# Row transposes of a fused encoder layer: from TensorE and a VectorE copy to transposing DMA

**Trace summary.** One profiled execution on the slowest core, in us unless ns is written; L12 is line 12 of the kernel. 1 busy time (PEld: TensorE's weight loads), 2 busy tenths in 40 slices (PEclk: granted clock), 3 DMA queues, 4 the chain that ended last, 5 costly groups with the idle time before them and its releaser, 6 DMA issues.

```text
span 905.2 us, 15847 instructions; the slowest of 8 cores (897.3 to 905.2 us)
## 1 busy us (share of the span) xinstructions
PE 790.6 (87%) x4876; PEld 454.7 (50%) x4918; DVE 576.4 (64%) x1011; ACT 533.4 (59%) x972; POOL 216.7 (24%) x288
## 2 busy tenths in 40 slices
PE   2478589579669778889999999999999999999995
PEld 1344244234234444556666644457777777754442
DVE  3477669768877877678888811128788778841111
ACT  1578859858858989756776721136666666632111
POOL 4100000000010013335555410104444444420100
PEclk9998899799999999989999999999999999999998
DMA  9981140453318227658888573333443443303333
GB/s 166 211 197 48 45 125 16 91 142 106 94 31 179 59 36 167 136 114 127 131 132 133 94 190 55 50 56 59 71 66 54 69 71 59 61 8 47 49 58 58
DMA packets 33331, 82.84 MB, mean 92 GB/s; under 512 B 13856, under 2 KB 14304, under 8 KB 32352
## 3 DMA queue, kind: packets, MB, share of 16 engines
q0 software_dynamic: 16656, 55.91, 38.5%
q1 hardware_dynamic: 16592, 25.91, 8.8%
HBM read 99.27 MB, written 20.62 MB: 132 GB/s over the span
## 4 chain that ended last, share of the span: by engine, by line
PE 69%; ACT 9%; DMA 8%; issue 6%; DVE 6%; POOL 1%; ACTq 0%; DVEq 0%; SPq 0%; POOLq 0%
PE ps L957 34%; PE ps L991 19%; PE ps L690 5%; PE ps L610 5%; DMA sb_r<-w_in 4%; PE ps L961 2%; DMA vns<-sb_arena 2%; DMA h<-sb_hn2T 2%; DVE sb_arena L1650 1%; PE ps L952 1%; ACT sb_arena L1066 1%; ACT sb_arena L1072 1%; DVE sb_arena L1944 1%; PE ps L621 1%; ACT sb_xio L1119 1%
## 5 line engine op out<-in xcount | busy, mean ns | idle before, releaser
L957 PE MATMUL ps<-sb_hn2T,sb_xio 128*128 128x343 bf16 (+1 forms) x2304 | 357.2, 312 | 7.9 <-DVE sb_arena L1944 5.9
L1944 DVE SCALAR_TENSOR_TENSOR sb_arena<-ps,sb_cst,sb_arena 128x341 f32<-128x341 f32 (+2 forms) x576 | 305.5, 590 | 61.0 <-ACT sb_arena L1400 60.6
L957 PEld LDWEIGHTS ps<-sb_hn2T,sb_xio 128*128 128x128 bf16 x2304 | 223.5, 99 | 119.9 <-issue 10.2
L1400 ACT ACTIVATE sb_arena<-ps,sb_cst 128x341 f32<-128x341 f32 (+2 forms) x288 | 187.1, 654 | 117.9 <-PE ps L957 46.3
L488 POOL TENSOR_TENSOR sb_arena<-sb_arena 128x342 bf16<-128x342 f32 x144 | 131.5, 914 | 234.7 <-ACT sb_arena L1381 179.6
L991 PE MATMUL ps<-sb_r,sb_arena 128*128 128x512 bf16 x799 | 175.2, 379 | 0.9
L991 PEld LDWEIGHTS ps<-sb_r,sb_arena 128*128 128x128 bf16 x816 | 79.8, 98 | 95.9
L1970 DVE SCALAR_TENSOR_TENSOR sb_bc<-ps,sb_smf,sb_bc 128x1024 f32<-128x1024 f32 x17 | 21.8, 1284 | 155.4 <-ACT sb_smf L1427 155.4
L610 PE MATMUL ps<-sb_arena,sb_r 128*128 128x512 bf16 (+1 forms) x469 | 97.1, 361 | 9.8 <-DMA sb_r<-w_in 3.6
L1422 ACT ACTIVATE sb_xio<-ps 128x1024 bf16<-128x1024 f32 x17 | 17.4, 1024 | 142.8 <-PE ps L991 142.8
L690 PE MATMUL ps<-sb_r,sb_arena 128*128 128x512 bf16 x265 | 65.6, 401 | 15.2 <-DVE sb_xio L1658 7.6
(11 more groups left out here) (125 smaller groups left out, 664.1 us busy)
## 6 DMA issues: line engine op xcount, KB each, us to landing
sb_xio<-w_up POOLq DMA_DIRECT2D x48, 512.0 KB, 6.1
sb_xio<-x SPq DMA_DIRECT2D x17, 512.0 KB, 6.5
sb_xio<-x POOLq DMA_DIRECT2D x17, 512.0 KB, 5.6
y<-sb_xio SPq DMA_DIRECT2D x17, 512.0 KB, 3.5
y<-sb_bc POOLq DMA_DIRECT2D x17, 512.0 KB, 5.4
sb_r<-w_down POOLq DMA_DIRECT2D x12, 512.0 KB, 7.0
sb_r<-w_in POOLq DMA_DIRECT2D x4, 1024.0 KB, 22.8
h<-sb_hn2T SPq DMA_DIRECT2D x9, 256.0 KB, 3.8
```

What stands on the lines that cost most here:

```text
L957: m = pe.matmul(bk[:, 0:n + 2], lhsT=wup[j % 3][:, kt, hb * 128:(hb + 1) * 128], rhs=hn2T[:, kt, t0:t0 + n + 2], start=(kt == 0), stop=(kt ...
L1400: act.activation(out=acc[:, 0:nq], in_=B[BANK[u] + i][:, 0:nq], func=AF.Identity, scale=C("wcf", 1, cc * 3), bias=C("bcf", 1, cc)).then_in ...
L1944: dve.scalar_tensor_tensor(out=acc[:, 0:nq], in0=bk[:, tap:tap + nq], scalar=C("wcf", 1, cc * 3 + tap), in1=acc[:, 0:nq], op0=ALU.mult, op ...
```

**Old kernel.**

| what | value |
|---|---|
| median of 3 runs | 908.95 us |
| the profiled execution's own time | 906.31 us |
| its span (slowest core) | 905.2 us |
| TensorE matmul busy | 790.6 us (87%) |
| VectorE busy | 576.4 us (64%) |
| ScalarE busy | 533.4 us (59%) |
| GpSimd busy | 216.7 us (24%) |
| chain that ended last, TensorE's share | 69% |
| chain that ended last, DMA's share | 8% |
| chain that ended last, VectorE's share | 6% |

**Computes.**

```python
hn = rmsnorm(x, g_pre1)                 # rows x 1024
z = hn @ w_in                           # 1024 x 2048: gate | xa | u | v
xa_c, new_conv = causal_dwconv(xa, conv_prev, w_conv_a, b_conv_a)
h, h_last = rg_lru(xa_c, h0, w_r, b_r, w_i, b_i, lam, reset_first)
ya = rmsnorm(h * jax.nn.gelu(gate_a), g_out_a)
vn = layernorm(v, g_v, b_v)
yb = rmsnorm(spatial_gate(u, vn, w_s, b_s), g_out_b)
mix = jnp.concatenate([ya, yb], axis=-1) @ w_o
x = x + rmsnorm(mix, g_post1)
hn2 = rmsnorm(x, g_pre2)
up = hn2 @ w_up                         # 1024 x 6144
upc, new_ffn = causal_dwconv(up, ffn_prev, w_conv_f, b_conv_f)
f = (jax.nn.gelu(upc[..., :D_FF]) * upc[..., D_FF:]) @ w_down
x = x + rmsnorm(f, g_post2)
```

**Patch.** Each tile's normed rows are now brought into place by a transposing DMA on SyncE's queue, straight from the row buffer. TensorE's transposes, the identity that they used, their accumulator bank and VectorE's copies are gone. The bank joins the projections' ring, which has five now. There are three row buffers instead of two, and the squares for the norms go to two scratch buffers of their own. The second half's rows are written to DRAM as plain rows and are transposed when they are loaded again, by one DMA of 1152 rows. The operand of the transposed tile begins at column 16 instead of 2. The spatial gate's product is built in place in its destination, without the two buffers between. The order of the work on every engine, and that of the ring and of the norms, is laid out anew.

```diff
-RB = [4, 5, 6, 7]
+RB = [4, 5, 6, 7, 0]
+NXB = 3
...
-    xnb = [ca.take([128, D], BF16) for _ in range(2)]
+    xnb = [ca.take([128, D], BF16) for _ in range(NXB)]
+    junk = [ca.take([128, D], BF16) for _ in range(2)]
...
+    def sp_tr(which, t):
+
+        k, s = block_of(t)
+        n = NORM[(which, t)]
+        sp.wait_ge(v_xn, n + 1)
+        if which == 2:
+            sp.dma_start_transpose(out=hn2T[:, :, H0 + gcol(t):H0 + gcol(t) + 128], in_=xnb[n % NXB][:, :]).then_inc(m_n2[t % 3], 16)
+            return
+        if k > 1:
+            sp.wait_ge(p_g, 4 * (k - 1))
+            sp.wait_ge(p_u, 4 * (k - 1))
+            sp.wait_ge(p_xa, 4 * (k - 1))
+            sp.wait_ge(p_v, tiles_of(k - 2)[-1] + 1)
+        sp.dma_start_transpose(out=hnT[k % 2][:, :, s * 128:(s + 1) * 128], in_=xnb[n % NXB][:, :]).then_inc(m_n1[t % 3], 16)
+
     def sp_h2(t):
-        sp.wait_ge(v_hn2, t + 1)
-        sp.dma_start(out=h2_d[:, :, hcol(t) - 2:hcol(t) + 126], in_=stg[:, :, :]).then_inc(m_h2, 16)
+        n = NORM[(2, t)]
+        sp.wait_ge(v_xn, n + 1)
+        sp.dma_start(out=h2_d[gcol(t):gcol(t) + 128, :], in_=xnb[n % NXB][:, :]).then_inc(m_n2[t % 3], 16)
...
-        sp.dma_start(out=hn2T[:, :, 2:HCOLS], in_=h2_d[:, :, :]).then_inc(m_h2l, 16)
+        sp.dma_start_transpose(out=hn2T[:, :, H0:HCOLS], in_=h2_d[:, :]).then_inc(m_h2l, 16)
...
-    def pe_norm(which, t):
-        n = NORM[(which, t)]
-        if n == 0:
-            pe.wait_ge(m_idb, 16)
-        pe.wait_ge(v_xn, n + 1)
-        if n > 0:
-
-            w, tb_ = KIND[n - 1]
-            pe.wait_ge(v_hn1 if w == 1 else v_hn2, tb_ + 1)
-        for kt in range(8):
-            m = pe.transpose(out=TRb[:, kt, :], in_=xnb[n % 2][:, kt * 128:(kt + 1) * 128], identity=identb[:, :])
-        m.then_inc(p_tr, 1)
+    def pe_hn(k):
+
+        for t in tiles_of(k)[-3:]:
+            pe.wait_ge(m_n1[t % 3], landed(t))
...
     def pe_v(k, s):
         t = tiles_of(k)[s]
-        pe.wait_ge(v_hn1, t + 1)
+        pe.wait_ge(m_n1[t % 3], landed(t))
...
-            pe.wait_ge(v_hn2, 9)
+            for t in (6, 7, 8):
+                pe.wait_ge(m_n2[t % 3], landed(t))
...
     def dve_xn(which, t):
         k, s = block_of(t)
         n = NORM[(which, t)]
-        if n >= 2:
-            dve.wait_ge(p_tr, n - 1)
+        if n >= NXB:
+
+            w, t0 = NORM_SEQ[n - NXB]
+            dve.wait_ge((m_n1 if w == 1 else m_n2)[t0 % 3], landed(t0))
...
-        dve.scalar_tensor_tensor(out=xnb[n % 2][:, :], in0=src, scalar=rs, in1=bc[:, g0:g0 + D], op0=ALU.mult,
+        dve.scalar_tensor_tensor(out=xnb[n % NXB][:, :], in0=src, scalar=rs, in1=bc[:, g0:g0 + D], op0=ALU.mult,
                                  op1=ALU.mult).then_inc(v_xn, 1)
-
-    def dve_hn1(t):
-        k, s = block_of(t)
-        dve.wait_ge(p_tr, NORM[(1, t)] + 1)
...
-        dve.tensor_copy(out=hnT[k % 2][:, :, s * 128:(s + 1) * 128], in_=TRb[:, :, :]).then_inc(v_hn1, 1)
-
-    def dve_hn2(t):
-        dve.wait_ge(p_tr, NORM[(2, t)] + 1)
-        if t > 8:
-            dve.wait_ge(m_h2, 16 * (t - 8))
-        dst = hn2T[:, :, hcol(t):hcol(t) + 128] if t in TILES[0] else stg[:, :, :]
-        dve.tensor_copy(out=dst, in_=TRb[:, :, :]).then_inc(v_hn2, 1)
```

More of the change, by code:

```diff
@@ L19 @@
 NSS = 128
-HCOLS = 2 + NPH + NSS
+H0 = 16
+HCOLS = H0 + NPH + NSS
 GCOLS = NPH + NSS
@@ L214, in S @@
         return sem(name)
-    m_cst, m_bc, m_gpre, m_gv, m_id, m_idb, m_ws, m_wri, m_vns, m_osm, m_gp2, m_h2, m_h2l, m_y = [S("m_" + n) for n in (
-        "cst", "bc", "gpre", "gv", "id", "idb", "ws", "wri", "vns", "osm", "gp2", "h2", "h2l", "y")]
+    m_cst, m_bc, m_gpre, m_gv, m_id, m_ws, m_wri, m_vns, m_osm, m_gp2, m_h2l = [S("m_" + n) for n in (
+        "cst", "bc", "gpre", "gv", "id", "ws", "wri", "vns", "osm", "gp2", "h2l")]
+    m_n1 = [S("m_n1_%d" % n) for n in range(3)]
+    m_n2 = [S("m_n2_%d" % n) for n in range(3)]
     m_x = [S("m_x%d" % n) for n in range(NXI)]
@@ L254, in width_of, with gcol, landed @@
         return 128 * len(BLK[k])
-    def hcol(t):
-        return 2 + ((t - 1) % 8 if t > 0 else 8) * 128
+    def gcol(t):
+        return ((t - 1) % 8 if t > 0 else 8) * 128
+    def landed(t):
+        return 16 * (t // 3 + 1)
     def block_of(t):
@@ L314, in sp_a @@
     def sp_a():
+        sp_load(0)
+        sp_load(2)
         sp_load(1)
-        sp_load(0)
         sp_cst()
         sp_gpre()
+        sp_load(3)
+        sp_tr(1, 0)
         sp_load(4)
-        sp_load(2)
-        sp_load(3)
+        sp_tr(1, 1)
+        sp_tr(1, 2)
+        sp_tr(1, 3)
+        sp_load(5)
+        sp_tr(1, 4)
         sp_gvb()
         sp_load(6)
-        sp_load(5)
-        sp_gains()
+        sp_load(7)
         sp_vns()
         sp_load(8)
-        sp_load(7)
+        sp_gains()
         sp_load(9)
-        sp_load(10)
-        sp_load(11)
-        sp_store(1)
-        sp_store(0)
-        sp_store(4)
[L335 to L339, removed]
-        sp_load(16)
-        sp_h2(0)
-        sp_load(15)
-        sp_store(5)
+        sp_tr(1, 7)
+        sp_tr(1, 5)
+        sp_tr(1, 6)
+        sp_load(11)
+        sp_tr(1, 8)
+        sp_load(10)
+        sp_tr(1, 9)
+        sp_tr(1, 10)
+        sp_tr(1, 11)
+        sp_h2(0)
+        sp_load(12)
+        sp_store(0)
+        sp_store(1)
+        sp_store(2)
+        sp_load(13)
+        sp_load(14)
+        sp_tr(1, 12)
+        sp_tr(2, 2)
+        sp_tr(2, 1)
+        sp_load(15)
+        sp_store(3)
+        sp_tr(2, 3)
+        sp_tr(1, 13)
+        sp_tr(2, 4)
+        sp_tr(1, 14)
+        sp_store(5)
+        sp_store(4)
+        sp_load(16)
+        sp_tr(1, 15)
+        sp_tr(2, 6)
+        sp_tr(2, 5)
+        sp_tr(1, 16)
+        sp_store(6)
         sp_store(7)
-        sp_store(6)
         sp_store(8)
-        sp_store(11)
+        sp_tr(2, 7)
         sp_store(9)
+        sp_tr(2, 8)
         sp_store(10)
         sp_h2(9)
-        sp_store(12)
+        sp_store(11)
+        sp_h2(11)
         sp_h2(10)
         sp_store(13)
-        sp_h2(11)
-        sp_h2(12)
-        sp_store(14)
+        sp_store(12)
         sp_store(15)
         sp_h2(13)
-        sp_h2(14)
+        sp_store(14)
+        sp_h2(12)
         sp_store(16)
@@ L372, in sp_program @@
         sp.wait_ge(p_ss, 10)
-        sp.wait_ge(p_tr, 34)
+        for n in range(3):
+            sp.wait_ge(m_n1[n], LASTN[n])
+            sp.wait_ge(m_n2[n], LASTN[n])
         sp.wait_ge(v_ys, 40)
@@ L477, in pool_unit @@
             pool.wait_ge(v_hin, 9)
-        if h == 0 and p == 0 and j == 13:
+        if h == 0 and p == 0 and j == 11:
             pool.wait_ge(p_wo, 17)
-            pool.wait_ge(p_tr, 34)
+            for i in range(3):
+                pool.wait_ge(m_n1[i], LASTN[i])
+                pool.wait_ge(m_n2[i], LASTN[i])
+            pool.wait_ge(a_s1, 17)
+            pool.wait_ge(a_s2, 17)
             pool.wait_ge(p_ss, 10)
@@ L569, in pe_ring @@
         n = RING[(kind, k, i)]
-        if n >= 4:
-            was, k0, i0 = RUSER[n - 4]
+        if n >= len(RB):
+            was, k0, i0 = RUSER[n - len(RB)]
             q0 = 4 * k0 + i0
@@ L719, in pe_a @@
         pe_xa(0, 1)
+        pe_xa(0, 2)
+        pe_xa(0, 3)
+        pe_g(0, 0)
         pe_ri(0, 0)
+        pe_s(0, 0)
         pe_ri(0, 1)
-        pe_norm(1, 2)
-        pe_s(0, 0)
+        pe_g(0, 1)
+        pe_g(0, 2)
+        pe_u(0, 0)
         pe_s(0, 1)
-        pe_xa(0, 2)
-        pe_u(0, 0)
+        pe_u(0, 1)
+        pe_g(0, 3)
         pe_s(0, 2)
-        pe_u(0, 1)
         pe_u(0, 2)
[L730 to L734, removed]
+        pe_s(0, 3)
+        pe_u(0, 3)
+        pe_ri(0, 2)
         pe_xa(1, 0)
-        pe_s(0, 3)
-        pe_g(0, 2)
         pe_xa(1, 1)
-        pe_u(0, 3)
-        pe_g(0, 3)
-        pe_ri(0, 2)
         pe_ri(0, 3)
@@ L760, in pe_a @@
         pe_s(1, 3)
-        pe_g(1, 0)
-        pe_u(1, 2)
         pe_g(1, 1)
         pe_g(1, 2)
+        pe_g(1, 3)
         pe_ri(1, 2)
+        pe_u(1, 2)
+        pe_ri(1, 3)
         pe_u(1, 3)
-        pe_ri(1, 3)
-        pe_norm(2, 0)
-        pe_g(1, 3)
+        pe_v(2, 0)
+        pe_v(2, 1)
+        pe_wo(0, 0)
         pe_ss(1, 1)
[L771 to L780, removed]
         pe_xa(2, 0)
         pe_xa(2, 1)
-        pe_norm(1, 9)
+        pe_v(2, 2)
+        pe_v(2, 3)
+        pe_ss(1, 0)
+        pe_g(2, 0)
+        pe_wo(1, 0)
+        pe_xa(2, 2)
+        pe_wo(1, 1)
         pe_s(2, 0)
-        pe_wo(1, 2)
-        pe_xa(2, 2)
-        pe_s(2, 1)
-        pe_xa(2, 3)
         pe_u(2, 0)
         pe_ri(2, 0)
-        pe_g(2, 0)
+        pe_s(2, 1)
+        pe_u(2, 1)
         pe_ri(2, 1)
-        pe_g(2, 1)
-        pe_s(2, 2)
-        pe_s(2, 3)
-        pe_u(2, 1)
-        pe_u(2, 2)
-        pe_wo(1, 3)
-        pe_g(2, 2)
-        pe_ri(2, 2)
-        pe_g(2, 3)
-        pe_ri(2, 3)
-        pe_u(2, 3)
-        pe_norm(2, 1)
-        pe_norm(1, 10)
+        pe_u(2, 2)
+        pe_s(2, 2)
+        pe_xa(2, 3)
+        pe_s(2, 3)
```

(378 more changed lines are left out.)

297 lines of the change are left out of this document (115 added, 182 removed), and 40 rows, old and new, of tables (NORM_SEQ, RING_SEQ).

**Estimate beforehand.** The prediction took chains between engines to bound the mixer and TensorE's own work to bound the kernel from about 390 us; 20 us from the mixer plus 5 us later, with DMA covered, gave 884 us, between 862 and 912.

**Outcome.** The kernel now needs 0.63% less time.

| | before | after |
|---|---|---|
| median of 20 runs each | 908.81 us | 905.32 us |
| ratio of after to before, 95% interval | | 0.9937 [0.9907, 0.9966] |
| spans of the eight cores in the profiled execution | 897.3 to 905.2 us | 885.3 to 908.5 us |
| TensorE matmul busy | 790.6 us | 769.2 us |
| VectorE busy | 576.4 us | 553.3 us |

The kernel became 0.6% faster by the ratio, some 5.7 us, where 25 us were forecast. The ratio is worked out from the fast executions alone and is not that of the medians over all executions, which lie 3.5 us apart. The profiled execution of the kernel after took 909.57 us, a little above the median. The work did go: TensorE lost 21.4 us and VectorE 23.1 us, about what the rows of before had.

The account below looks back on a forecast made before the run.

Parts of the forecast that it names:

- may take three times as long under the down-projection before TensorE waits: Reload of the second half, 21.3 us as a plain load: could take three times that under the down-projection without holding TensorE.
- 4 to 8 us, covered by the rows being normed ahead.: Each of 25 transposing DMAs of 256 KB: assumed to take 4 to 8 us, hidden because rows are normed ahead.
- The start, said to be bound by the weight loads and to stay as it is: Start-up share of TensorE's 37.9 us and VectorE's 17.2 us of waits: bounded by weight loads, so not gained.
- The sum itself: Whole kernel: two thirds of about 30 us in the mixer, 20 us, plus 5 us later; 908.95 - 25 is 884.
- the one for what was added: Added DMA, 25 transposes of 256 KB and the transposing reload: assumed covered, with no cost in the sum.
- eight of the transposes, 5 us: Stretch from about 390 us on that TensorE fills: eight of 34 transposes lie there, and removing them gives 5 us.
- The way to the other side: Slow transposing DMAs, 12 us or more, delay SyncE's queue; projections begin 8 us or more late, about 935 us; slower 0.16.

**Why the prediction failed: the work left, but DMA held up TensorE in three places.**

**What was forecast.** 24.0 us of transposes would leave TensorE and 23.3 us of copies VectorE; part of that and of the waits would be gained, 25 us, and the transposing DMA that takes their place would be covered and cost nothing. The time would be 884 us.

**What came.** 905.32 us against 908.81, ratio 0.9937 [0.9907, 0.9966], a gain of 5.7 us.

**The main cause.** The expected gain is there and is given back to DMA waits of TensorE. Two edits show it. In the kernel after, the second half's rows are loaded again from DRAM by one transposing DMA; with a plain load in its place, which leaves their transposing out, the kernel took 893.7 us. With the up-projection's first weight loads held until the last mixer tile's transpose had landed, it took 896.4 us, in executions between 890 and 902. With both edits it took 879.6 us, ratio 0.9682, which by the ratios is 23 us below the kernel after and 29 us below the kernel before.

**The first step that failed: the reload "may take three times as long under the down-projection before TensorE waits".** It did take three times as long, 61.6 us against 21.3, and landed before the second half needed it. But the forecast asked only who waits for the reload, not who shares the DMA engines with it. GpSimd's additions of the down-projection's result tiles into the output y were issued meanwhile, and one landed after 43.3 us, where before the longest in this stage took 10.3 us on any core. VectorE waited 34.7 us for its buffer, and TensorE 19.0 us for VectorE. On the slowest core the first down-projection took 104.6 us instead of 82.7. The stall differs from core to core (0 to 21.9 us), and the time is that of the last core. With the plain load and all else equal, the stage took 82.4 to 82.7 us on every core: 8.9 us of the time by the ratios.

**The step beside it: "4 to 8 us, covered by the rows being normed ahead."** As a typical size this was even too much: a tile's transpose lands in 2.8 to 3.5 us at the median. It failed as a bound. The last mixer tile's transpose took 15.7 us, because the same normed row tile that releases it also releases three up-projection loads of 512 KB, and TensorE stood 11.6 us ahead of that tile's product. The norm was not ahead there: it was the latest piece of the chain. With the loads held back the transpose landed in 4.6 us and the first down-projection began 13 us earlier. In the time, holding the loads was worth 14.3 us where the reload was plain; alone its effect on the time is not clear of the scatter.

**The start, said to be bound by the weight loads and to stay as it is.** It did not stay. Before, TensorE transposed the rows of tile 0, the first one worked on, from a buffer on chip and began its product at 21 us. After, the rows go through the DMA engines while the software queue fills 92.7% of their time, and the product began at 37.3 us. With that transfer left out and constants in its place, on top of both other edits, the kernel took 872.2 us instead of 879.6. A plain copy of 32 KB in its place came just as late (15.4 us), so this delay belongs to the place and not to the transposing.

**The sum itself.** The term that failed is the one for what was added: it stood in the sum with nothing, and measured 23 us in the reload and the last tile's transpose, and 7 to 8 more at the start. The gains were sized about right in total. The first down-projection began 14.6 us earlier in the kernel after (501.8 us instead of 516.4), 26.9 us earlier with both edits, and 34.5 with tile 0's transfer left out too. But that the 25 us come so near is in part luck. The sum put eight of the transposes, 5 us, into the stretch from 390 us on that TensorE fills, and none lies there: before, all 272 transposing matmuls of the slowest core started between 13.6 and 387.7 us.

```profile
L601 PE MATMUL ps<-sb_identb,sb_arena x272: 216/219/314, 13.6 to 387.7; 128*128 128x128 bf16 x136
```

From 420 to 440 us TensorE is busy 20.00 of 20 us with 139 matmuls before and after. From the begin of the first down-projection to the end the cores took 384.8 us on average before and 385.0 with both edits, so the whole gain lies ahead of it. How it divides between the transposes, the copies, the fifth bank and the new order was not tried.

**The way to the other side.** The forecast's rival was a transposing DMA of 12 us or more each, so that VectorE waits for row buffers and the time is about 935 us. Two of the 25 tile transposes on the slowest core were that slow, not all, VectorE waited 1.5 us in all for a row buffer, and the time lay between the forecast and the rival.

**Read with the Trainium skill.** The Trainium skill, "Advanced Engine Details and Errata", section "X-Bar Transpose (TRN2)", has transposing DMAs as fast as regular ones. For tiles of 256 KB the trace agrees, 2.8 us against 3.0 for the plain store. For the reload it does not: 61.6 us against 21.6 for a plain load of the same bytes, and that measurement decides. The Trainium skill, "DMA: Bandwidth & Descriptors", section "Rules for kernel authors", says that transfers from SyncE, ScalarE and GpSimd run on the same 16 DMA engines and interleave; the trace agrees, as SyncE's transposing reload kept GpSimd's addition in flight for 43.3 us, and beside the plain load none took more than 9.2 us on the slowest core.

**What to carry to other kernels.**

When work moves from an engine to DMA, look up in the DMA view what else is in flight in each of the places where it will land, and who waits for those transfers: the price is not the median landing time but that of the one or two transfers that meet a burst. Look above all for a transfer that is released by the same event as a burst of prefetches; one wait in front of the prefetch was worth 14 us here, once the stall behind the reload was gone. And on these eight cores the stall behind a contended transfer scattered from 0 to 21.9 us, and the time is that of the last core, not of the mean.

**What the runs showed of the hardware.**

- A transposing load of 2304 KB from DRAM took 61.6 us on the slowest core and 40.3 us on the quickest one, against 21.6 us for a plain load of as many bytes (17.6 to 23.3 over the cores). While it ran on the slowest core, the DMA share read 1.44 and 1.38 at only 50 to 63 GB/s.
- A transpose on chip of 256 KB landed in about 3 us at the median and in 14.9 to 19.5 us beside weight loads; a plain copy of 32 KB in the place of the first one took 15.4 us.
- The stretch that holds TensorE's stall of 19.0 us has a granted clock of 0.68 and the next one 0.80, a mix of the two levels of 1.2 and 2.4 GHz; matmuls behind the stall took up to 631 ns where they take 379 otherwise, which added some 3 us to it.
